# Three products of the own stage made at the end of the mix stage, and the last two stores left in flight across the stage border

## The chip, the cores and the metric

The kernel runs on the 8 cores of one Trainium2 chip: two dies of four cores, all running the same program on their own share. PE is TensorE (matrix products), PEld its weight loads, ACT is ScalarE, DVE is VectorE, POOL is GpSimd, and SP is SyncE, which issues the transfers. The metric is the device time of the slowest core, in microseconds: 1177.55 us as the median of 3 runs (1176.33 to 1177.65). One more execution was profiled; it took 1180.2 us, and the trace read here is that of its slowest core, core 6.

## The reference, cut to what matters

One layer: two recurrences side by side (a Mamba-2 scan and a gated delta rule) on projections of the normalised input, merged by gates, then a feed-forward block with a convolution. Everything is float32.

```python
D_MODEL, SEQ, N_META, DEC_BATCH, DEC_SEQ, CHUNK = 1024, 1024, 16, 8, 4, 64
D_INNER, SSM_HEADS, SSM_HEAD_DIM, SSM_GROUPS, SSM_STATE = 2048, 32, 64, 4, 128
GDN_HEADS, GDN_DK, GDN_DV, D_FF = 8, 128, 128, 2816

def mixer_block(x, ...):
    h = rmsnorm(x, norm_w)
    z, xbc, dt_raw, qkv, a_raw, b_raw, gate, mg_ssm, mg_gdn = split_cols(h @ w_in, IN_SIZES)
    xbc, new_ssm_conv = causal_dwconv(xbc, s_ssm_conv, ssm_conv_w)      # 4 taps over positions
    xbc = jax.nn.silu(xbc + ssm_conv_b)
    xs, Bm, Cm = split_cols(xbc, (D_INNER, SSM_GROUPS * SSM_STATE, SSM_GROUPS * SSM_STATE))
    dt = jax.nn.softplus((dt_raw + ssm_dt_bias).astype(f32))
    A = -jnp.exp(ssm_a_log.astype(f32))
    qkv, new_gdn_conv = causal_dwconv(qkv, s_gdn_conv, gdn_conv_w)
    qkv = jax.nn.silu(qkv)
    q, k = l2norm(q...) * (GDN_DK ** -0.5), l2norm(k...)
    g = -jnp.exp(gdn_a_log.astype(f32)) * jax.nn.softplus((a_raw + gdn_dt_bias).astype(f32))
    beta = jax.nn.sigmoid(b_raw.astype(f32))
    for n in segments:          # (16 meta tokens, 1024 prompt tokens) or (4 new tokens)
        y1, hs = ssd_segment(xs, Bm, Cm, dt, A, hs)      # h_t = exp(dt_t A) h_{t-1} + dt_t x_t B_t^T, y_t = h_t C_t
        y2, S = gdn_segment(q, k, v, g, beta, S)         # S_t = e^g_t (I - b_t k_t k_t^T) S_{t-1} + b_t k_t v_t^T, o_t = S_t^T q_t
    y_ssm = rmsnorm((y_ssm + ssm_d * xs) * silu(z), by group) @ w_ssm_out
    y_gdn = (rmsnorm(y_gdn, gdn_norm_w) * silu(gate)) @ w_gdn_out
    merged = jax.nn.sigmoid(mg_ssm) * y_ssm + jax.nn.sigmoid(mg_gdn) * y_gdn
    return x + merged @ w_o, hs, new_ssm_conv, S, new_gdn_conv

def conv_ffn(x, s_conv, norm_w, w_up, conv_w, conv_b, w_down):
    gt, up = split_cols(rmsnorm(x, norm_w) @ w_up, (D_FF, D_FF))
    gt, new_conv = causal_dwconv(gt, s_conv, conv_w)     # 3 taps
    return x + (jax.nn.silu(gt + conv_b) * up) @ w_down, new_conv

# run once on [meta tokens, prompt] from zero states and once on the 8 running sequences from theirs;
# returned: y = rmsnorm(x, norm_f_w) of both, and the ssm, conv, gdn and ffn states after them
```

## The kernel before, in words

Each core owns 128 prompt rows and one running sequence. To have the states ahead of its rows it projects all 1040 prompt positions (plus its 4 new tokens) itself for the channels that feed the recurrences, and only its own 138 rows for the rest. `program` runs five stages, each a block in which every engine has its own instruction stream and which ends for all engines together (the releaser shown as L92): `mix_phase`, `own_phase`, `prefix_phase`, `scan_phase`, `tail_phase`.

`mix_phase` normalises the input, keeps the own rows (`own_rows`, 8 x 138 columns), and makes 36 channel tiles of x, B, k and v over all positions, two tiles at a time (18 pairs), each pair by seven block products of a Strassen-Winograd scheme, in 6 PSUM banks `ps` and 2 banks `gps`. Each tile is joined in `U` (two sets of two tiles, alternating by pair), convolved in `Y`, and finished by ScalarE into `O` (L591, L592), which SyncE stores to the scratch tensor `projected` (`store`, L402). There is one `O` for each of the pair's two tiles, so ScalarE waits for the last store before it writes again. Behind the last pair, PE makes five "early" products (L161, from `early_w`, `w` and `temp`) for the last five gate tiles of the own stage. SyncE, once two of these are made, loads the own stage's first two weight tiles into the same place `c_first_w` (L421), stores the last two tiles, stores the new convolution rows (L426), and waits for all of that to land: its waits end the block.

`own_phase` makes 47 products u = 0 to 46 of a 1024 x 128 weight tile with the own rows: `full_product`, 8 steps along the contraction, seen as 16 matmuls of 128 x 138 each. The weights lie in a ring of 9 places; SyncE loads tile u + 9 when product u is made (`load`, L969), in program order with all its other transfers. PE writes product u into bank u mod 4 and first waits for

```python
                if u >= BANKS:
                    pe.wait_ge(evacuated, u - BANKS + 1)
```

The first 12 products are C and q tiles: ScalarE's `stage(u)` copies the product to `U` (L1097, L1098: the evacuation), then makes the first tap (L1105), which for u = 0 waits for the convolution constants `cw`, `cb`, `old` (L974 to L976); VectorE makes the other taps, and `finish(u - 1)` writes the result. Products 12 to 35 are z and gate tiles (L1182), 36 to 46 merge gates (L1190), stored by SyncE (L1000). Beside certain u stand side jobs (`side`): decay sums at u = 12 to 33, and the sizes of the k rows, which are read back from `projected` (`load_k`, L990) at u = 12 and 24 and squared by ScalarE at u = 16 and 29 (L1146).

## Time and profile before

| what | us |
|---|---|
| median of 3 runs | 1177.55 |
| profiled execution | 1180.2 |
| its span (first to last instruction, core 6) | 1178.0 |
| PE busy, share of the span | 1085.4, 92% |
| DVE, ACT, POOL busy | 731.1, 469.0, 353.5 |

The spans of the eight cores lie between 1166.3 and 1178.0 us, their mean granted TensorE clocks between 0.935 and 0.943 of full speed. A row of a timeline gives start, duration, engine, source line, operation, output and inputs by the program's names, shapes, and in brackets how long the engine was idle before it and what released it. Matmuls overlap, so the time for a run of them is read from start to start.

### The profile page before, as it was taken

The page shows a single profiled execution, that of the slowest core. Times are in us where ns is not written, and L with a number is a line of the kernel's source. Part 1 is how long each engine was busy: PE and PEld are TensorE (multiplying, and loading weights), DVE is VectorE, ACT ScalarE, POOL GpSimd, SP SyncE. Part 2 cuts the span into 40 slices and gives each one's busy share as a digit, 9 for nine tenths or more (in the row PEclk, how much of TensorE's full clock was granted, in tenths as well). Part 3 has the DMA queues.
Part 4 walks back from the last instruction along what each step waited for, and adds up shares of the span by engine and source line. Part 5 has one row for each costly group of instructions (what it writes and reads, how often), then busy time and mean ns, then how long its engine had stood idle before and what let it go on. Part 6 is the DMA issues. An engine that isn't in the chain of part 4 may idle for free. (4 is left out here: it accounts for less than half of the span.)

```text
span 1178.0 us, 22740 instructions; the slowest of 8 cores (1166.3 to 1178.0 us)
## 1 busy us (share of the span) xinstructions
PE 1085.4 (92%) x8533; PEld 1024.8 (87%) x8533; DVE 731.1 (62%) x1581; ACT 469.0 (40%) x1054; POOL 353.5 (30%) x414
## 2 busy tenths in 40 slices
PE   3579999999999997999979999999789898999997
PEld 2479999999999997889968888888579678999997
DVE  3887788757888784462147777777386863234421
ACT  3445554525554543553334334434335432022210
POOL 1054555524555641340042211222051530001100
PEclk9889999999999998778869999999887989999999
DMA  7013333332334328978643222340220026999970
GB/s 193 10 36 88 103 100 118 101 109 82 109 100 118 100 68 267 313 243 258 193 119 81 57 51 58 81 93 2 57 82 1 20 90 224 314 332 333 316 258 19
DMA packets 93556, 156.01 MB, mean 132 GB/s; under 512 B 18066, under 2 KB 57618, under 8 KB 92810
## 3 DMA queue, kind: packets, MB, share of 16 engines
q1 hardware_dynamic: 93450, 154.58, 42.6%
q8 instruction: 69, 1.13, 0.4%
q14 instruction: 37, 0.30, 0.1%
HBM read 130.06 MB, written 24.50 MB: 131 GB/s over the span
## 5 line engine op out<-in xcount | busy, mean ns | idle before, releaser
L488 PE MATMUL pps<-h_hi,pwh 128*128 128x262 f32 x1008 | 289.3, 287 | 20.1 <-DVE pwl L695 10.1
L488 PE MATMUL pps<-h_lo,pwh 128*128 128x262 f32 x1008 | 288.1, 286 | 0.0
L488 PE MATMUL pps<-h_hi,pwl 128*128 128x262 f32 x1008 | 287.7, 285 | 0.0
L488 PEld LDWEIGHTS pps<-h_hi,pwh 128*128 128x128 f32 x1008 | 192.5, 191 | 21.3 <-DVE pwl L695 10.5
L488 PEld LDWEIGHTS pps<-h_lo,pwh 128*128 128x128 f32 x1008 | 193.1, 192 | 0.0
L488 PEld LDWEIGHTS pps<-h_hi,pwl 128*128 128x128 f32 x1008 | 192.6, 191 | 0.0
L730 DVE SCALAR_TENSOR_TENSOR p_flat<-p_flat,p_cw 128x1047 f32<-128x1047 f32 x108 | 147.6, 1367 | 0.1
L1730 POOL TENSOR_TENSOR f_mats<-f_AT,c_levels 128x512 f32<-128x512 f32 x49 | 60.3, 1267 | 153.9 <-DVE f_AT L1674 153.9
L695 DVE TENSOR_TENSOR pwl<-pw,pwh 128x512 fp32r<-128x512 f32 x72 | 80.4, 1116 | 23.1 <-ACT pwh L557 22.8
L1706 DVE TENSOR_TENSOR f_D<-f_D,f_ps 128x128 f32<-128x128 f32 (+1 forms) x336 | 69.5, 269 | 40.2 <-PE f_ps L1557 39.8
L161 PE MATMUL o_ps<-c_own_rows,o_w 128*128 128x138 f32 x560 | 82.9, 319 | 0.0
L161 PEld LDWEIGHTS o_ps<-c_own_rows,o_w 128*128 128x128 f32 x560 | 81.6, 225 | 0.6
L580 ACT ACTIVATE p_flat<-p_flat,p_cb,p_cw 128x1047 f32<-128x1047 f32 x36 | 45.5, 1264 | 51.8 <-DVE p_flat L718 49.9
L868 POOL COPY p_new<-p_flat 128x3 f32<-128x3 f32 x36 | 42.5, 1182 | 75.3 <-DVE p_flat L720 75.3
L695 DVE TENSOR_TENSOR pwl<-ptemp,pwh 128x512 fp32r<-128x512 f32 x54 | 38.7, 717 | 42.1 <-ACT pwh L557 41.9
L569 ACT ACTIVATE p_flat<-pps 128x262 f32<-128x262 f32 x102 | 37.8, 384 | 62.9 <-PE pps L488 62.9
L842 POOL TENSOR_TENSOR ptemp<-pw 128x512 f32<-128x512 f32 x18 | 26.2, 1458 | 120.7 <-DMA pw<-in_w_in 119.5
L1616 ACT ACTIVATE f_TL<-f_D 128x128 f32<-128x128 f32 x140 | 35.7, 304 | 65.9 <-DVE f_D L1706 53.1
L557 ACT ACTIVATE pwh<-pw 128x512 fp32r<-128x512 f32 x72 | 45.1, 627 | 40.4 <-PE pps L488 40.1
L1540 PE MATMUL f_ps<-f_D,f_mats 128*128 128x128 f32 x336 | 49.2, 287 | 8.1 <-issue 4.7
L1555 PE MATMUL f_ps<-f_X,f_TL 128*128 128x128 f32 x280 | 56.5, 285 | 0.0
L1557 PE MATMUL f_ps<-f_TL,f_X 128*128 128x128 f32 x280 | 55.6, 281 | 0.0
(471 smaller groups left out, 2266.8 us busy)
## 6 DMA issues: line engine op xcount, KB each, us to landing
projected<-pO SPq DMA_DIRECT2D x36, 522.0 KB, 4.5
pw<-in_w_in SPq DMA_DIRECT2D x72, 256.0 KB, 4.6
o_w<-in_w_own SPq DMA_DIRECT2D x35, 512.0 KB, 8.1
c_first_w<-in_w_own SPq DMA_DIRECT2D x10, 512.0 KB, 8.7
c_xb<-projected SPq DMA_DIRECT2D x17, 256.0 KB, 4.4
f_kv<-projected SPq DMA_DIRECT2D x4, 1024.0 KB, 7.6
t_w<-in_w_up SPq DMA_DIRECT2D x8, 512.0 KB, 12.5
o_kl<-projected SPq DMA_DIRECT2D x2, 1792.0 KB, 11.8
```

Of the source, the lines that this page charges most:

```text
L161: ins = pe.matmul(out, w[:, k, :], x[:, k, :], start=begins and k == 0, stop=ends and k == n - 1)
L488: ins = pe.matmul(out, l[s % RING][:, k, :], r[b][:, j, k, :], start=(begins and k == 0 and a == 0), stop=(k == HK - 1 and a == 2), skip_g ...
L557: act.activation(placed(wh, s), weights_of(s), ACT.Copy).then_inc(w_hi.sem, 1)
L580: act.activation(Y[:, u, 0:UP], U[:, p % 2, u, 0:UP], ACT.Identity, bias=cb[:, m:m + 1], scale=cw[:, m, 0:1]).then_inc(first_tap[u].sem, 1)
L695: dve.tensor_tensor(placed(wl, s), weights_of(s), placed(wh, s).bitcast(F32), ALU.subtract).then_inc(w_lo.sem, 1)
L730: dve.scalar_tensor_tensor(out=Y[:, u, 0:UP], in0=U[:, p % 2, u, j:j + UP], scalar=cw[:, m, j:j + 1], in1=Y[:, u, 0:UP], op0=ALU.mult, op1 ...
L868: pool.tensor_copy(new[:, m, 0:3], U[:, p % 2, u, TP:TP + 3])
L1540: ins = pe.matmul(ps[0:c, XBANK + half, pair % 2 * P:pair % 2 * P + width(l)], mats[n % 2][0:c, l + 1, pair, :], both(n, 0, pair, l + 1), ...
L1555: pe.matmul(ps[0:m, CBANK + half, at], Dn[0:c, 1, 0, pair, 0:m] if end else TL[0:c, pair, 0:m], late(X[0:c, pair, :]) if end else X[0:c, p ...
L1557: ins = pe.matmul(ps[0:m, CBANK + half, at1], X[0:c, pair, 0:m], late(Dn[0:c, 1, 1, pair, :]) if end else TL[0:c, pair, 0:w], start=True, ...
L1706: ins = dve.tensor_tensor(to, to, change, ALU.subtract)
L1730: pool.tensor_tensor(mats[n % 2][0:c, l, :, :], AT[0:c, :, :], bmid(lev[0:c, l, :], HH), ALU.mult).then_inc(p_mat, 1)
```

## The change

The mix stage loads the own stage's weight tiles 0 to 2 into three of its buffers that are no longer used (`side`, and the two tiles of the `U` set of the pair before the last), ahead of the load into `c_first_w`, which now takes tiles 3 and 4. Behind the early products PE makes own products 0 to 2 into three of the mix stage's banks; they count on the own stage's semaphore `product`. The own stage's PE starts at product 3, with the ring shifted by three; everyone else still handles all 47. For this the PSUM banks become one tensor for the mix, own and prefix stages, and `O` and its store semaphores outlive the mix stage. The block of the mix stage now stores conv_new first, issues the last two stores behind it and does not wait for them; the own stage waits for them (SyncE before the first read of the k rows, VectorE before it writes `raw`, which now lies in `O` with `soft`, `logs` and `size`).

```diff
-        ps = ctx.enter_context(nc.psum_tensor("pps", [P, 6, 512], F32))
-        gps = ctx.enter_context(nc.psum_tensor("gps", [P, 2, 512], F32))
-
-        O = sb("pO", [P, 2, T])
...
+        head_w = [cut(side, 0, KD, P)] + [U[:, (LASTP - 1) % 2, u, 0:KD * P].rearrange("p (k n) -> p k n", n=P) for u in range(2)]
+        assert len(head_w) == HEAD
...
-        stored = Loads(nc, "p_stored", 2)
+        head_in = [nc.alloc_semaphore(f"p_head_in{n}") for n in range(HEAD)]
...
+            sp.dma_start(head_w[0], d["w_own"][0]).then_inc(head_in[0], 16)
+            for u in range(2):
+                sp.wait_ge(finished[u].sem, finished[u].at(LASTP - 1))
+                sp.wait_ge(new_got[u].sem, new_got[u].at(LASTP - 1))
+                sp.dma_start(head_w[1 + u], d["w_own"][1 + u]).then_inc(head_in[1 + u], 16)
             sp.wait_ge(early_product, 2)
-            sp.dma_start(early_w[:, :, :, :], d["w_own"][0:2].rearrange("u p k n -> p u k n")).then_inc(next_in, 16)
-            store(1, LASTP)
-            store(0, LASTP)
+            sp.dma_start(early_w[:, :, :, :], d["w_own"][HEAD:HEAD + 2].rearrange("u p k n -> p u k n")).then_inc(next_in, 16)
             for u in range(2):
                 sp.wait_ge(new_got[u].sem, new_got[u].at(LASTP))
             sp.dma_start(d["conv_new"], new[:, :, :]).then_inc(outputs_written, 16)
+            store(1, LASTP)
+            store(0, LASTP)
             sp.wait_ge(outputs_written, OUTPUTS["conv_new"])
-            for u in range(2):
-                sp.wait_ge(stored.sems[u], stored.at(LASTP))
             sp.wait_ge(early_kept, 1)
             sp.wait_ge(next_in, 16)
...
+            pe.wait_ge(joined[0].sem, joined[0].at(LASTP, 4))
+            for n in range(HEAD):
+                pe.wait_ge(head_in[n], 16)
+                full_product(pe, ps[:, n, 0:NPROJ], head_w[n], own_rows, True, True).then_inc(own_product, 1)
...
-        raw, soft, logs, size = (sb(f"o_{n}", [P, NCH, 48]) for n in ("raw", "soft", "logs", "size"))
+        raw, soft, logs, size = (O[:, n // 2, n % 2 * NCH * 48:(n % 2 + 1) * NCH * 48].rearrange("p (t h) -> p t h", h=48) for n in range(4))
...
+        ps, tps = banks[:, 0:BANKS, :], banks[:, BANKS:, :]
...
+        def place(u):
+
+            return (u - HEAD) % RAW
...
-                if u >= RAW:
+                if u >= HEAD + RAW:
                     sp.wait_ge(product, u - RAW + 1)
-                sp.dma_start(w[u % RAW][:, :, :], d["w_own"][u]).then_inc(w_in[u % RAW], 16)
+                sp.dma_start(w[place(u)][:, :, :], d["w_own"][u]).then_inc(w_in[place(u)], 16)
 
             sp.dma_start(con["ident"][:, :], d["masks"][:, MASK_AT["ident"]:MASK_AT["ident"] + P]).then_inc(kept_in, 16)
-            for u in range(FIRST, FIRST + 2):
-                load(u)
+            load(HEAD + FIRST)
             sp.dma_start(cw[:, :, :], d["own_conv_w"]).then_inc(consts_in, 16)
             sp.dma_start(cb[:, :], d["own_conv_b"]).then_inc(consts_in, 16)
             sp.dma_start(old[:, :, :], d["own_conv_old"]).then_inc(consts_in, 16)
-            for u in range(FIRST + 2, RAW):
+            for u in range(HEAD + FIRST + 1, HEAD + RAW):
...
-            for u in range(NU):
+            for u in range(HEAD, NU):
                 if u + RAW < NU:
                     load(u + RAW)
+                if u == K_AT[0]:
+                    for i in range(2):
+                        sp.wait_ge(stored.sems[i], stored.at(CT // 2 - 1))
                 if u in K_AT:
                     load_k(K_AT.index(u))
...
-            for u in range(NU):
-
-                if u >= FIRST:
-                    pe.wait_ge(w_in[u % RAW], 16 * (u // RAW + (u % RAW >= FIRST)))
+            for u in range(HEAD, NU):
+
+                if u >= HEAD + FIRST:
+                    pe.wait_ge(w_in[place(u)], 16 * ((u - HEAD) // RAW + (place(u) >= FIRST)))
                 if u >= BANKS:
                     pe.wait_ge(evacuated, u - BANKS + 1)
-                full_product(pe, ps[:, u % BANKS, 0:NPROJ], w[u % RAW], x, True, True).then_inc(product, 1)
+                full_product(pe, ps[:, u % BANKS, 0:NPROJ], w[place(u)], x, True, True).then_inc(product, 1)
                 side(u)
...
                 if u == RAW_AT:
+                    for i in range(2):
+                        dve.wait_ge(stored.sems[i], stored.at(CT // 2 - 1))
                     dve.wait_ge(rows_in, 80)
...
+            by_channel, own_rows, early_gates, first_w, O = (allocator(to_own, nc)(n, shape) for n, shape in (
+                ("c_by_channel", [P, TABLE_END]), ("c_own_rows", [P, KD, NPROJ]), ("c_early_gates", [P, EARLY, NTAIL]), ("c_first_w", [P, 2, KD, P]),
+                ("c_O", [P, 2, T])))
+            ps = whole.enter_context(nc.psum_tensor("c_ps", [P, 8, 512], F32))
+            stored, own_product = Loads(nc, "c_stored", 2), nc.alloc_semaphore("c_own_product")
+            mix_phase(nc, d, ones, scratch, by_channel, own_rows, early_gates, first_w, O, ps, stored, own_product, outputs_written)
```

`cut`, `full_product` and `store` are as before. The own stage's ScalarE, VectorE and GpSimd streams are otherwise unchanged.

## Rows read from the trace of the kernel before

**Rows 1.** Page, part 2: TensorE's granted clock in 40 equal slices, in tenths.
```profile
PEclk9889999999999998778869999999887989999999
```
**Rows 2.** Windows of core 6: busy us (x instructions) by engine, granted clock, DMA share, GB/s.
```profile
445.00:450.00 5.00, 5.00 (x46) 5.00 (x45) 4.90 (x4) 0.11 (x1) 1.50 (x4) 1.00 0.99 314
...
455.00:460.00 5.00, 1.21 (x5) 1.24 (x6) 0.88 (x2) 1.24 (x1) 1.03 (x11) 0.77 0.28 106
460.00:465.00 5.00, 5.00 (x26) 5.00 (x25) 0.20 (x1) 0.39 (x3) 0.00 (x0) 0.55 0.79 249
...
485.00:490.00 5.00, 5.00 (x28) 5.00 (x27) 0.97 (x3) 1.15 (x5) 0.43 (x3) 0.60 1.02 349
515.00:520.00 5.00, 5.00 (x28) 4.98 (x27) 2.08 (x2) 0.28 (x1) 0.00 (x0) 0.60 0.28 115
515.00:588.00 73.00, 72.55 (x487) 67.92 (x485) 16.32 (x35) 26.66 (x48) 0.00 (x0) 0.80 0.71 214
620.00:625.00 5.00, 5.00 (x40) 5.00 (x39) 3.94 (x12) 1.56 (x6) 0.00 (x0) 0.81 0.01 3
630.00:635.00 5.00, 5.00 (x42) 4.47 (x40) 4.50 (x17) 2.76 (x4) 0.00 (x0) 1.00 0.00 0
1050.00:1055.00 5.00, 5.00 (x46) 5.00 (x45) 1.64 (x7) 3.08 (x7) 0.43 (x3) 1.00 0.99 333
```
**Rows 3.** PE's timeline of core 6: start, us, instruction, count, idle time before and its releaser.
```profile
446.73 3.81 PE L161 MATMUL gps<-c_own_rows,pw 128*128 128x134 f32 x32
450.39 1.99 PE L161 MATMUL gps<-c_own_rows,ptemp 128*128 128x134 f32 x16
458.80 6.83 PE L161 MATMUL o_ps<-c_own_rows,c_first_w 128*128 128x138 f32 x32 [6.42 <-PEq L92]
465.45 16.03 PE L161 MATMUL o_ps<-c_own_rows,o_w 128*128 128x138 f32 x112
484.33 6.13 PE L161 MATMUL o_ps<-c_own_rows,c_first_w 128*128 128x138 f32 x32 [2.85 <-DMA c_first_w<-in_w_own]
490.29 4.70 PE L161 MATMUL o_ps<-c_own_rows,o_w 128*128 128x138 f32 x32
...
513.32 0.94 PE L1039 MATMUL o_tps<-o_adt,o_tri 128*128 128x320 f32 x2 [1.52 <-DVE o_adt L1229]
...
583.08 4.71 PE L161 MATMUL o_ps<-c_own_rows,c_first_w 128*128 128x138 f32 x32
```
**Rows 4.** SyncE's timeline of core 6 at the border: start and us of the issues.
```profile
438.12 5.59 SPq L402 DMA_DIRECT2D projected<-pO  x2
446.93 0.38 SPq L421 DMA_DIRECT2D c_first_w<-in_w_own  x1
...
454.27 0.38 SPq L426 DMA_DIRECT2D out_conv_new<-p_new  x1
...
461.62 0.43 SPq L976 DMA_DIRECT2D o_old<-in_own_conv_old  x1
```
**Rows 5.** DMA issues of 435 to 475 us: count, KB each, median us to landing.
```profile
c_first_w<-in_w_own SPq DMA_DIRECT2D x1, 1024.0 KB, 7.6
...
out_conv_new<-p_new SPq DMA_DIRECT2D x1, 108.0 KB, 3.3
...
o_old<-in_own_conv_old SPq DMA_DIRECT2D x1, 18.0 KB, 5.4
```
**Rows 6.** ScalarE's timeline of core 6 at the border and at the K rows.
```profile
452.67 1.07 ACT L591 ACTIVATE pO<-p_flat 128x1040 f32<-128x1040 f32 x1 [0.75 <-DMA projected<-pO]
...
458.76 1.28 ACT L1088 ACT_TABLE_LOAD   x1 [4.65 <-PEq L92]
...
467.35 0.50 ACT L1105 ACTIVATE o_Y<-o_U,o_cb,o_cw 128x138 f32<-128x138 f32 x1 [4.15 <-POOL o_U L1330]
...
467.92 0.16 ACT L1098 ACTIVATE o_U<-o_ps 128x4 f32<-128x4 f32 x1
...
508.85 3.19 ACT L1146 ACTIVATE o_kl<-o_kl 128x3584 f32<-128x3584 f32 x1 [3.15 <-DMA o_kl<-projected]
```

More of the change, by code:

```diff
@@ L205, with mix_phase @@
     "conv_new", "own_conv_new", "prompt_ssm", "prompt_gdn", "running_ssm", "running_gdn", "ffn_new", "y"))}
-def mix_phase(nc, d, ones, scratch, by_channel, own_rows, early_gates, early_w, outputs_written):
+HEAD = 3
+def mix_phase(nc, d, ones, scratch, by_channel, own_rows, early_gates, early_w, O, banks, stored, own_product, outputs_written):
     UW, UP = 3 + TP + 7 * NB, TP + 7 * NB
@@ L218, in mix_phase @@
         nw, eps, spare = sb("pnw", [P, KD]), sb("peps", [P, 1]), sb("pspare", [P, 4])
-        ps = ctx.enter_context(nc.psum_tensor("pps", [P, 6, 512], F32))
-        gps = ctx.enter_context(nc.psum_tensor("gps", [P, 2, 512], F32))
-        O = sb("pO", [P, 2, T])
+        ps, gps = banks[:, 0:6, :], banks[:, 6:8, :]
         xh = [sb(f"h_hi{b}", [P, 7, KD // 2, GW[b]], F32R) for b in range(2)]
@@ L894, in _, with own_phase @@
             get_new(LASTP)
-def own_phase(nc, d, ones, con, tab, lean, scratch, sums, by_channel, x, early_gates, first_w, first_kv, first_xb, own, gates_out, outputs_written):
+def own_phase(nc, d, ones, con, tab, lean, scratch, sums, by_channel, x, early_gates, first_w, O, banks, stored, product, first_kv, first_xb, own, gates_out,
+              outputs_written):
     NU, RAW, BANKS, FIRST, GATES = NOT + NMG - EARLY, 9, 4, 2, 4
@@ L930, in own_phase @@
         eps_set, early_done, early_out = sem("eps_set"), sem("early_done"), sem("early_out")
-        product, evacuated = sem("product"), sem("evacuated")
+        evacuated = sem("evacuated")
         old_put, first_tap, taps, finished, new_got, own_zeroed = (sem(n) for n in (
@@ L1337, in _, with prefix_phase @@
                                    base=-a * H, pattern=[[-1, H], [0, C]], channel_multiplier=1).then_inc(sel_made, 1)
-def prefix_phase(nc, tab, con, lean, scratch, sums, S, h, first_kv, first_xb, first_chunk):
+def prefix_phase(nc, tab, con, lean, scratch, sums, S, h, first_kv, first_xb, first_chunk, ps):
     c, HH, LEVELS = C, HG // 2, 7
@@ L3051, in program @@
                         ("c_kv0", [P, KT + VT, C]), ("c_xb0", [P, 4, HPG * PS // P + 1, C])))
-                    own_phase(nc, d, ones, con, tab, lean, scratch, sums, by_channel, own_rows, early_gates, first_w, first_kv, first_xb, own, gates, outputs_written)
+                    own_phase(nc, d, ones, con, tab, lean, scratch, sums, by_channel, own_rows, early_gates, first_w, O, ps, stored, own_product, first_kv, first_xb, own, gates,
+                              outputs_written)
                     to_own.close()
-                    prefix_phase(nc, tab, con, lean, scratch, sums, S, h, first_kv, first_xb, first_chunk)
+                    prefix_phase(nc, tab, con, lean, scratch, sums, S, h, first_kv, first_xb, first_chunk, ps)
                 sb = allocator(whole, nc)
@@ L3064, in program @@
                 used = nc.alloc_semaphore("t_used")
-                ps = whole.enter_context(nc.psum_tensor("c_ps", [P, 8, 512], F32))
                 scan_phase(nc, d, tab, con, scratch, sums, own, S, h, first_chunk, lent, tail_w, w_in, ps, used, outputs_written)
```

6 lines of the change are left out of this document (removed).

## The prediction

> **What bounds the kernel now.** I read the slices of the span first, for the stage in question. PE is busy nearly throughout, so its pace and its pauses set the time, and the only long stretch below full granted clock is slices 16 to 20, the own stage and its surroundings [rows 1]. Next the windows: the mix stage ends at clock 1.00, the border between mix and own stage (452 to 459 us) leaves PE almost idle, then the clock is 0.55, then 0.81 up to some point between 625 and 630 us [rows 2]. Then PE's own timeline, to see what each pause waits for [rows 3]: 6.42 us at the border, 2.85 us for product 9's weights (numbering the own stage's 47 products from 0), 1.52 us for a VectorE result; otherwise product follows product, seven (112 matmuls) in 16.03 us from 465.45, or 2.29 us each. The stage's last pair ends at 587.8. So up to 484 us the stage is paced by a queue of transfers, after that by PE at 0.81.
>
> The SyncE timeline with the landings says what ends the border [rows 4, 5]. The block's last wait is on the conv_new transfer, issued at 454.27 and landed 3.3 us later, at 457.6; the own stage's engines start at 458.76, so leaving a block costs 1.2 us. The next weights, issued at 446.93, had landed by 454.5.
>
> **Term 1, three products leave the own stage.** 3 x 2.29 = 6.9 us less on PE behind the point where the stage is PE-paced. In the mix stage they stand behind the five early products, at clock 1.00: those take 3.66 us a pair from start to start (446.73, 450.39) [rows 3], 1.83 each, 1.88 with 138 columns instead of 134, 5.6 us for three. Bounds: 5.6 here, 10 at the pace of the own stage's first pair (458.80 to 465.45, 6.65 us). They lie in the 6.42 us in which PE had nothing to do, if their weights are there.
>
> **Term 2, the border moves.** Their weights are 3 x 512 KB = 1.57 MB more in a queue that is already at 0.99 share and 314 GB/s in 445 to 450 us [rows 2]: 5.0 us (4.5 at the highest rate of these rows, 349; 6.3 at the lowest loaded one, 249). SyncE issues them directly after the two stores whose issues end at 443.7 [rows 4], so ahead of the next weights (446.93), in whose landing the block still ends. That transfer lands at 454.5 + 5.0 = 459.5 instead of 454.5; conv_new is now issued right behind it and the two last stores are no longer waited for. With 1.2 us the own stage starts at 460.7, against 458.76: +2.0. From below the bound is PE itself: early products end at 452.4, the heads at 458.0, start at 459.2, +0.4; from above 454.5 + 6.3 + 1.2 = 462.0, +3.2. I take +2.0, from the window nearest in time. The heads' weights land behind the store that frees ScalarE at 452.67 [rows 6], one each 1.7 us, so their products end near 458.7, before the border opens. The stores' order in front of them is kept, so ScalarE's last two tiles end as before.
>
> **Term 3, a pause that the border hid.** Own products 0 to 2 lie finished in banks 0 to 2. Product 3 takes bank 3; product 4 needs product 0's evacuation, which follows ScalarE's table load (1.28 us at the border) at once. Product 5 needs product 1's, and ScalarE reaches that only behind the first tap of tile 0, which waits for the conv constants: before, o_old is issued 2.86 us past the border, lands 5.4 us later at 467.0, the tap starts at 467.35 and product 1's evacuation ends at 468.08, 9.3 us past the border [rows 4 to 6]. Before, PE was then just past its slow first pair and product 2, and nothing waited. Now one weight load fewer stands ahead of the constants (0.45 us of issue), so this comes 8.8 us past the border, at 469.5, while products 3 and 4 end at 460.7 + 2 x 1.88 = 464.5. PE stands still for 5.0 us. What the clock does then is read from two rows: after 6.42 us idle a pair took 6.65 us, after 2.85 us idle 5.96 (484.33 to 490.29), against 4.58 in steady run. So products 5 and 6 take about 6.3, to 475.8; products 7 to 11 take 5 x 2.29 to 487.2. ScalarE, with the products waiting for it, stays ahead of PE from there.
>
> Product 12 takes the place of product 9, both the first load of the ring's second turn; before, its landing ended PE's 2.85 us pause at 484.3. Moved with the border it lands 2.0 later, at 486.3, just before PE comes. So product 12 starts at 487.2 where product 9 started at 484.33: +2.9 given back (+1.4 with the border at its lower bound, +4.1 at its upper). But PE no longer waits there, and the cold pair behind that wait costs 4.58 instead of 5.96: -1.4, or nothing if the load lands a little later than PE.
>
> **What is moved at no cost.** The K rows' load stands 12 weight loads behind load 9 before, 9 behind load 12 now; at the 1.5 us per 512 KB of 349 GB/s they land about 508.8 + 2 - 4.6 = 506 against 508.85, while PE is 5 us earlier. ScalarE's square of them (3.19 us) [rows 6], and behind it the evacuations of products 17 and on, can go at 509.5; PE wants the bank of 17 for product 21 near 513, so 3 us of cover are left and 0 is taken. The VectorE chain that PE waited 1.52 us for starts from a PE result and moves along. The new waits on `stored` (SyncE before the K rows, with loads and gate stores behind it; VectorE at product 12) ask for stores some 25 us old. Tiles laid into O, and one shared PSUM tensor, change no instruction.
>
> **Sum.** -6.9 + 2.9 - 1.4 = -5.4 us. The profiled execution, 1180.2 us with 1178.0 in its span, would become 1174.8; it lies 2.65 above the median of the runs shown, 1177.55, which becomes 1172.2. With the bounds above, -6.9 to -2.8, and some play in the pauses, this case spans 1169.5 to 1175.
>
> **Rivals.**
>
> *The clock stays full.* If the shorter pauses leave the own stage at 1.00, PE's work from 515 to 587.8, 73 us at 0.80 [rows 2, 3], shrinks by a fifth, 14.6 us: 1157.6. Ahead of that the queue and the VectorE chain hold the time. For it: the same line's products run at 1.00 before the border, and in the tail stage at 1050 us. Against: the 5.0 us pause of term 3 comes on all cores together, as the border's does, and behind the later pauses of the stage (0.60 in the rows at 485 and 515 us) the clock came back to no more than 0.81. The Trainium skill ("TensorE: Matmul & The Clock Gate", section "Seeing it yourself") tells of a peak-current limiter that takes a whole die to 13/16 of the clock and holds it while the load lasts; by that the stage stays at 0.81 and this rival falls. The trace agrees for the own stage (0.81) and not for the tail stage (1.00 with PE as full), so the rule doesn't settle it. Chance 0.13.
>
> *The queue takes it back.* At 249 GB/s the border moves by 3.2, and the two stores (1.07 MB), which before were done when the own loads came, stand ahead of the constants for another 2: they land at 470, product 1 is evacuated near 472.7, product 12 starts near 490.4, +6.1, and with a wait for its weights the cold pair remains: -6.9 + 6.1 = -0.8, 1176.8. For it: the queue is the stage's bound up to 484. Against: 455 to 460 us had a share of only 0.28 to fill. Chance 0.18.
>
> *The lower clock outlasts its stage.* The 0.81 holds some 40 us past the own stage's last product. The run of these products, from the early ones on, is now broken by a shorter pause; if the lower level stays d us longer in the prefix stage, where PE is busy throughout, that costs 0.19 d. It eats the gain at d = 28; with 60 us the time is 1183.6. Against: the release follows a light stretch that the change does not touch. Chance 0.09.
>
> The change does what it says in any of these; that the heads' weights come too late for the border is in term 2's upper bound.
>
> **How the numbers follow.** Forecast 0.60, full clock 0.13, queue 0.18, longer hold 0.09. A measurement of this kernel tells about 0.2%, 2.4 us, from no change. Faster by more: 0.13 + nearly all of the forecast (0.56) + 0.01 of the queue = 0.70; within: 0.04 + 0.16 = 0.20; slower: 0.09 + 0.01 = 0.10. The range runs from 1160, which leaves out most of the full-clock case, to 1179.5, which leaves out the longer hold.
>
> **What would show it.** Right: three products of 16 matmuls behind the early ones at 1.00; the own stage's first matmul near 460.7; after two products an idle time of some 5 us, ended by ScalarE's evacuation; clock near 0.5 after it, then 0.81; no idle time at the ring's second turn; last product 5 to 6 us earlier. Wrong: a start at or below 459, no pause after two products, 1.00 in the own stage, a wait for weights near 486, or the last product where it was.

## The result, and the profile after

The changed kernel takes 1172.94 us, median of 15 runs, against 1177.65 us of the kernel before beside it: ratio 0.9944, 95% interval 0.9922 to 0.9966. The forecast was 1172.2. The number agrees, the way to it only in part: two steps of the sum failed, and two of the rivals happened as well, each on some of the cores; that what was missed cancels is luck. The ratios compare only fast runs, which are picked by die, so that some runs with nothing but the 0.81 told of below drop out of them and the experiments are better read from pairs of cores and from medians.

The profiled execution took 1175.83 us. The first view is the page's row of granted clock (its slowest core, as in [rows 1]), the second the span and mean granted clock of each core:

```profile
PEclk8799999999999999888868999999988989999999
```
```profile
core 0: 1169.0 us, clock 0.943
...
core 4: 1173.8 us, clock 0.940
core 5: 1166.2 us, clock 0.942
core 6: 1152.5 us, clock 0.962
core 7: 1154.7 us, clock 0.962
```

The low stretch is still there and begins one slice later than in [rows 1] (at slice 17 instead of 16), but cores 6 and 7 have none and are done 11 to 21 us earlier. Over all traces of this case the 0.81 comes by pairs of cores (0-1, 2-3, 4-5, 6-7), on both cores of a pair within 1 us, each counted from its own start. So the slowest core, which is the metric, is a question of which pairs fall to 0.81, when, and for how long. On core 4 the windows show it (columns as in [rows 2]):

```profile
455.00:460.00 5.00, 1.44 (x13) 1.27 (x11) 0.04 (x1) 0.10 (x1) 0.11 (x1) 0.96 0.95 305
460.00:465.00 5.00, 5.00 (x30) 5.00 (x31) 1.04 (x2) 1.53 (x3) 0.92 (x11) 0.70 0.51 134
465.00:470.00 5.00, 2.30 (x20) 2.13 (x18) 2.08 (x6) 2.69 (x6) 1.13 (x7) 1.00 0.89 237
...
475.00:480.00 5.00, 5.00 (x44) 5.00 (x44) 4.38 (x13) 4.43 (x21) 2.40 (x12) 1.00 0.49 160
...
485.00:490.00 5.00, 0.00 (x0) 0.00 (x0) 0.00 (x0) 0.00 (x0) 4.76 (x2) 0.69 0.93 297
490.00:495.00 5.00, 4.52 (x26) 4.34 (x27) 0.00 (x0) 0.28 (x1) 4.85 (x2) 0.63 1.01 342
495.00:500.00 5.00, 5.00 (x40) 5.00 (x40) 1.69 (x3) 4.18 (x8) 4.86 (x2) 0.89 1.01 351
500.00:515.00 15.00, 15.00 (x104) 14.58 (x103) 4.96 (x8) 8.43 (x15) 1.99 (x1) 0.81 0.99 345
...
655.00:660.00 5.00, 5.00 (x37) 4.76 (x36) 3.94 (x12) 1.53 (x7) 0.00 (x0) 0.83 0.00 2
660.00:670.00 10.00, 10.00 (x82) 8.30 (x80) 7.35 (x29) 5.26 (x11) 1.63 (x2) 1.00 0.01 2
```

The border now leaves the clock at 0.70 in the window behind it (0.55 before), then it is 1.00 from 465 to 485, PE stands still from 482 to 490, and only behind this second restart it goes to 0.81, some 30 us later than before, and stays there to 660 (before: to between 625 and 630 [rows 2]). PE's timeline of the same core, to be laid beside [rows 3]:

```profile
450.51 2.05 PE L161 MATMUL c_ps<-c_own_rows,p_side 128*128 128x138 f32 x16
452.40 3.98 PE L161 MATMUL c_ps<-c_own_rows,p_flat 128*128 128x138 f32 x32
459.93 5.49 PE L161 MATMUL c_ps<-c_own_rows,c_first_w 128*128 128x138 f32 x32 [3.56 <-PEq L92]
468.12 2.13 PE L161 MATMUL c_ps<-c_own_rows,o_w 128*128 128x138 f32 x16 [2.70 <-ACT o_U L1114]
470.61 11.56 PE L161 MATMUL c_ps<-c_own_rows,o_w 128*128 128x138 f32 x96 [0.36 <-ACT o_U L1114]
490.48 3.71 PE L161 MATMUL c_ps<-c_own_rows,c_first_w 128*128 128x138 f32 x16 [8.31 <-DMA c_first_w<-in_w_own]
```

SyncE's issues of this core [rows 4]:

```profile
445.22 0.38 SPq L429 DMA_DIRECT2D c_first_w<-in_w_own  x1
445.69 0.42 SPq L432 DMA_DIRECT2D out_conv_new<-p_new  x1
449.06 2.37 SPq L405 DMA_DIRECT2D projected<-c_O  x2
459.89 0.35 SPq L985 DMA_DIRECT2D c_ident<-in_masks  x1
...
470.30 0.67 SPq L998 DMA_DIRECT2D o_masks<-in_masks  x1
471.02 1.19 SPq L983 DMA_DIRECT2D c_first_w<-in_w_own  x2
```

The three products stand where the change puts them, at 1.00 (450.51 to 456.38); the own stage starts at 459.93. Then 2.70 us go by for ScalarE's evacuation behind the conv constants, and 8.31 us for product 12's weights, issued at 471.02 behind the 1152 KB of masks and landed when PE starts again.

### The profile page after: what moved, and what is told of

It reads as the page before. It is cut to its first block and busy times, and to the rows that moved or that the text cites. A ratio compares the mean times of both kernels' runs of the same rounds, so it can differ in the third digit from the quotient of the medians.

```text
span 1173.8 us, 22743 instructions; the slowest of 8 cores (1152.5 to 1173.8 us)
## 1 busy us (share of the span) xinstructions
PE 1078.8 (92%) x8533; PEld 1017.6 (87%) x8533; DVE 719.9 (61%) x1581; ACT 468.7 (40%) x1054; POOL 355.1 (30%) x414
## 5 line engine op out<-in xcount | busy, mean ns | idle before, releaser
L494 PE MATMUL c_ps<-h_hi,pwh 128*128 128x262 f32 x1008 | 289.4, 287 | 19.9 <-DVE pwl L705 10.1
L494 PE MATMUL c_ps<-h_lo,pwh 128*128 128x262 f32 x1008 | 288.2, 286 | 0.0
L494 PE MATMUL c_ps<-h_hi,pwl 128*128 128x262 f32 x1008 | 288.1, 286 | 0.0
L494 PEld LDWEIGHTS c_ps<-h_hi,pwh 128*128 128x128 f32 x1008 | 192.7, 191 | 21.1 <-DVE pwl L705 10.5
L494 PEld LDWEIGHTS c_ps<-h_lo,pwh 128*128 128x128 f32 x1008 | 193.2, 192 | 0.0
L494 PEld LDWEIGHTS c_ps<-h_hi,pwl 128*128 128x128 f32 x1008 | 192.8, 191 | 0.0
L1724 DVE TENSOR_TENSOR f_D<-f_D,c_ps 128x128 f32<-128x128 f32 (+1 forms) x336 | 69.6, 270 | 42.6 <-PE c_ps L1575 42.3
L161 PE MATMUL c_ps<-c_own_rows,o_w 128*128 128x138 f32 x544 | 76.5, 309 | 3.1 <-ACT o_U L1114 3.1
L161 PEld LDWEIGHTS c_ps<-c_own_rows,o_w 128*128 128x128 f32 x544 | 75.2, 215 | 3.8 <-issue 3.4
L1573 PE MATMUL c_ps<-f_X,f_TL 128*128 128x128 f32 x280 | 57.7, 290 | 0.0
```

The costliest lines, as they stand in the source:

```text
L161: ins = pe.matmul(out, w[:, k, :], x[:, k, :], start=begins and k == 0, stop=ends and k == n - 1)
L494: ins = pe.matmul(out, l[s % RING][:, k, :], r[b][:, j, k, :], start=(begins and k == 0 and a == 0), stop=(k == HK - 1 and a == 2), skip_g ...
L1573: pe.matmul(ps[0:m, CBANK + half, at], Dn[0:c, 1, 0, pair, 0:m] if end else TL[0:c, pair, 0:m], late(X[0:c, pair, :]) if end else X[0:c, p ...
L1724: ins = dve.tensor_tensor(to, to, change, ALU.subtract)
```

## The experiments

**How the runs are counted.** A pair of cores counts as fallen when its mean granted clock over the execution lies between 0.93 and 0.955, as at 1.00 above that (fallen pairs lie near 0.94, the others near 0.96); its time is the span of its slower core. Pairs below 0.93, which the kernel before shows too, are not counted; in the one such pair that a trace holds (cores 6 and 7 of b_masks_late) the 0.81 is there twice, from 82 to 243 us and from 480 to 643. The fourth column of times is the median of the runs in which no pair lies below 0.93, with their number. The kernel before is the sum over the runs beside the experiments, on three chips: 110 of 115 pairs fall on that of the two with the masks late, a_stores_waited and a_no_heads, 30 of 31 on that of b_warm_both, a_filler_consts and a_best_filler, 105 of 106 on that of the other five. The chip of the changed kernel's 15 runs is not on record.

| kernel | pairs fallen | median of pairs at 1.00, us | median of fallen pairs, us | median of all runs, us | median without a pair below 0.93, us (runs) | ratio to before, 95% interval |
|---|---|---|---|---|---|---|
| before | 245 of 252 | 1163.7 (7 pairs) | 1171.5 | | 1176.7 (49) | |
| changed | 24 of 53 | 1154.7 | 1169.2 | 1172.94 | 1172.4 (11) | 0.9944 [0.9922, 0.9966] |
| b_masks_late | 41 of 43 | 1161.1 (2) | 1167.6 | 1171.54 | 1171.3 (8) | 0.9960 [0.9912, 1.0008] |
| a_masks_late | 8 of 40 | 1155.1 | 1170.1 | 1173.40 | 1164.9 (8) | 0.9903 [0.9852, 0.9954] |
| a_stores_waited | 24 of 46 | 1156.9 | 1172.6 | 1175.80 | 1175.5 (11) | 0.9949 [0.9903, 0.9995] |
| a_no_heads | 16 of 42 | 1161.6 | 1170.8 | 1176.33 | 1173.8 (8) | 0.9943 [0.9892, 0.9993] |
| b_warm_border | 29 of 46 | 1164.2 | 1175.3 | 1180.01 | 1179.9 (11) | 1.0025 [1.0006, 1.0045] |
| b_warm_both | 2 of 24 | 1164.7 | 1182.8 (2) | 1168.38 | 1168.4 (6) | 0.9898 [0.9852, 0.9943] |
| a_hold | 20 of 22 | 1154.6 (2) | 1166.5 | 1172.64 | 1172.5 (5) | 0.9956 [0.9939, 0.9973] |
| a_filler | 0 of 16 | 1154.0 | none | 1158.09 | 1158.1 (4) | 0.9844 [0.9824, 0.9864] |
| a_filler_past | 11 of 32 | 1158.1 | 1173.4 | 1175.19 | 1175.2 (8) | 0.9943 [0.9902, 0.9983] |
| a_best | 5 of 31 | 1151.5 | 1168.4 | 1162.11 | 1156.4 (7) | 0.9840 [0.9806, 0.9874] |
| a_filler_consts | 1 of 24 | 1154.2 | 1167.9 (1) | 1157.85 | 1157.8 (6) | 0.9829 [0.9773, 0.9884] |
| a_best_filler | 1 of 24 | 1154.0 | 1167.0 (1) | 1157.72 | 1157.7 (6) | 0.9827 [0.9766, 0.9888] |

### Is the queue the wait at the ring's turn? (b_masks_late, a_masks_late)

```diff
-            sp.dma_start(masks_raw[:, :], d["masks"][:, first:first + masks_raw.shape[1]]).then_inc(masks_in, 16)
...
                 if u + RAW < NU:
                     load(u + RAW)
+                if u == 14:
+                    sp.dma_start(masks_raw[:, :], d["masks"][:, first:first + masks_raw.shape[1]]).then_inc(masks_in, 16)
...
-                if u == SOFT_AT:
+                if u == 25:
                     act.wait_ge(masks_in, 16)
```

> The kernel before with the same edit of the masks alone. The prediction's term 3 holds product 9's wait (2.85 us) and the cold pair behind it (1.4 us) to be the queue's doing: both should go, and the border's 5 to 7 us stay, so that all cores still fall to 0.81 near 465 us: 1177.5 - 4.3 = 1173 to 1174. If the border's pause alone brings the fall to 0.81, every pair of cores falls; if the second pause has a share in it, some pairs stay at 1.00, and the slowest core is still in a pair that fell. Rival (the queue is no bound): 1176 to 1178.

> The changed kernel, with the 1.15 MB load of the masks taken from the head of the own stage's queue to behind the load of product 23, and ScalarE's casts of them moved with it. Theory (the transfers of the own stage set the ring's second turn): the queue ahead of product 12's weights loses what took about 8 us in the kernel before (landing 474.9 to 483.0), so PE's wait there, 1.5 to 8.3 us by core, falls below 1.5 us on all cores; on pairs of cores that then still fall to 0.81 the own stage ends 3 to 5 us earlier, but the 162 us of the low level then reach further into the prefix stage or start earlier, so the median is 1168 to 1172; if the fall to 0.81 is brought on by PE restarting after that wait, most pairs stay at 1.00 and the median is 1155 to 1160. Rival (the dense products bring the fall, whatever pause stands before them): the fall comes on as many pairs of cores as in the changed kernel, but some 10 us earlier, and the time is 1168 to 1173. Rival (the queue's length is set by the weights alone): the wait stays, time 1172 to 1174.

In both the wait for the ring's second turn shrinks: in the profiled runs to at most 1.9 us from 1.0 to 4.1 in the kernel before, to at most 1.05 us from 1.5 to 8.3 in the changed one. PE's timeline of core 4 of the kernel before with the masks late:

```profile
457.36 6.16 PE L161 MATMUL o_ps<-c_own_rows,c_first_w 128*128 128x138 f32 x32 [7.33 <-PEq L92]
463.35 15.97 PE L161 MATMUL o_ps<-c_own_rows,o_w 128*128 128x138 f32 x112
480.80 4.82 PE L161 MATMUL o_ps<-c_own_rows,c_first_w 128*128 128x138 f32 x32 [1.48 <-DMA c_first_w<-in_w_own]
```

The pair behind the wait takes 4.82 us, not the 6.13 of [rows 3]. Fallen pairs gain 3.9 us (1171.5 to 1167.6), close to the 4.3 that the prediction's two rows give, though the interval of the ratio still holds 1; 41 of 43 fall, at 465 to 466 us in the three counted pairs of the trace, so the second pause is not what brings it there. In the changed kernel the same edit lowers the falls to 8 of 40; the two of the profiled execution fall at 473 and 476. Most pairs thus stay at 1.00, as the theory has it, but its 1155 to 1160 was missed: without a fallen pair four runs took 1158.1 to 1162.4, and one or two such pairs made four others 1167.5 to 1174.9.

### What the parts of the change do (a_stores_waited, a_no_heads)

```diff
+            for u in range(2):
+                sp.wait_ge(stored.sems[u], stored.at(LASTP))
             sp.wait_ge(early_kept, 1)
```

> The changed kernel, with the mix block waiting again for its two last stores before the border. The prediction gives the crossing of the stores nothing of its own: the block ends in the landing of the next weights either way. By that the border moves by less than 1 us and the time is 1172 to 1174. Rival (the stores are what the border saved): their landing ends 2 to 3 us later than the weights', the own stage starts at 462 instead of 460, and the constants and product 12's weights come as much later: 1174 to 1176; with a longer border more pairs of cores fall to 0.81.

The rival was nearer, 1175.8, but not in the falls: 24 of 46 pairs are hardly more than 24 of 53. SyncE's timeline of core 2 of it:

```profile
450.44 2.58 SPq L405 DMA_DIRECT2D projected<-c_O  x2
463.65 0.33 SPq L987 DMA_DIRECT2D c_ident<-in_masks  x1
```

The own stage starts 22.1 us behind the first early product there, 18.8 on the same core of the changed kernel; over the eight cores it is 20.1 against 17.3. With the heads' weights ahead of them, the stores land behind the next weights (460.5 and 461.5 against 458.3 on core 4 of the changed kernel), so leaving them in flight is worth 2.8 us of border, and in the table 2.2 us on pairs at 1.00 and 3.4 on fallen ones. The prediction gave this part no term.

```diff
-HEAD = 3
+HEAD = 0
```

(The loads of the heads' weights go with it.)

> The changed kernel without its heads: all of the own stage's products are made in the own stage again, and the stores still cross the border. The prediction's sum gives 6.9 us to the three products, less the 2.0 by which their weights move the border; without them the border opens near 457 and the stage has three products more: 1175 to 1177, and every pair of cores falls to 0.81 as before. Rival (the crossing of the stores and the shorter border give the gain): 1171 to 1173.

The border's pause is 2.6 to 4.3 us, and against the expectation 26 of 42 pairs stay at 1.00. Against this kernel the heads are worth 6.9 us on pairs at 1.00 (1161.6 to 1154.7) and 1.6 us on fallen ones (1170.8 to 1169.2). Term 1 is there, but on the pairs that set the time most of it goes elsewhere. The expected 1175 to 1177 holds for the median of all runs alone; without a pair below 0.93 it is 1173.8. One row of PE on core 4, whose clock stays off 0.81 throughout, is to be kept in mind for what follows:

```profile
482.88 6.25 PE L161 MATMUL c_ps<-c_own_rows,c_first_w 128*128 128x138 f32 x32 [7.88 <-DMA c_first_w<-in_w_own]
```

That pause is longer than any of the borders before (5.2 to 7.2 us), and no fall follows.

### Is it the pause? (b_warm_border, a_hold, b_warm_both)

```diff
                 full_product(pe, early_place(n, 1), early_weights[n], own_rows[:, :, NPROJ - NTAIL:NPROJ], True, True).then_inc(early_product, 1)
+            pe.wait_ge(joined[0].sem, joined[0].at(LASTP, 4))
+            for n in range(3):
+                full_product(pe, ps[:, n, 0:NPROJ], own_rows[:, :, 0:P], own_rows, True, True)
```

> The kernel before, with three products of no use (48 matmuls on the own rows alone, no transfer) behind the early ones at the end of the mix stage; nothing else differs. They end at 458.0, before the border opens, so they take no time of their own. Theory (PE's 5 to 7 us without work at the border bring the 0.81): the pause shrinks to 1 to 2 us, most pairs of cores stay at 1.00 as in the changed kernel (there 29 of 53), and the time of the pairs that stay is that of the few such pairs of the kernel before, 1163 to 1166; the median is 1168 to 1173, and some run with no pair at 0.81 is below 1167. Rival (the dense products of the own stage bring it, and the changed kernel escapes by another part of the change, its shorter queue or fewer products): 96% of the pairs still fall and the median stays at 1174 to 1178.

PE's timeline of its slowest core, 3:

```profile
450.66 5.83 PE L161 MATMUL pps<-c_own_rows 128*128 128x138 f32 x48
457.55 4.01 PE L161 MATMUL o_ps<-c_own_rows,c_first_w 128*128 128x138 f32 x32 [1.06 <-PEq L92]
463.68 15.07 PE L161 MATMUL o_ps<-c_own_rows,o_w 128*128 128x138 f32 x112 [2.13 <-DMA o_w<-in_w_own]
485.78 6.53 PE L161 MATMUL o_ps<-c_own_rows,c_first_w 128*128 128x138 f32 x32 [7.02 <-DMA c_first_w<-in_w_own]
```

With the border filled the stage's first pair takes 4.01 us instead of 6.83 [rows 3], and no pair of this execution falls at 465 any more. But PE comes earlier to the ring's turn and waits longer there (4.4 to 7.8 us on the eight cores), and all pairs of this execution fall behind that restart, at 490 to 493. Fallen pairs now take 1175.3 instead of 1171.5: in the traces the way from the first early product to the own stage's last is 1.0 us longer than before, and that from there to the end of the prefix stage 2.9, under the later level. A filled pause alone made the kernel slower (ratio 1.0025), which neither theory had foreseen.

```diff
+            for n in range(8):
+                if n:
+                    pool.wait_ge(hold, n)
+                pool.memset(diff[:, :, :], 0.0).then_inc(hold, 1)
...
+            pe.wait_ge(hold, 8)
             for u in range(HEAD, NU):
```

> The changed kernel, with PE held back at the start of the own stage until GpSimd has made eight memsets of no use, some 3.5 us (the 128x504 memset of the kernel before took 534 ns); transfers and constants don't wait. Theory (the pause at the border decides): with 5 to 7 us of pause nearly all pairs fall to 0.81 again, at 465 to 470 instead of 472 to 501, and their time is 1167 to 1173, not 3.5 us above that of the changed kernel's fallen pairs (1169.2), since the early fall costs less; no run is below 1165. Rival (the border's length has no part in it): about half of the pairs still stay at 1.00, and since the hold is partly taken from the later waits for constants and weights the times are those of the changed kernel plus 0 to 3 us.

The opposite edit does the opposite: with PE held at the border (4.7 to 6.3 us of pause), 20 of 22 pairs fall. Core 0, the beginning of its own stage and the end of the level in the prefix stage:

```profile
460.00:465.00 5.00, 0.79 (x3) 0.79 (x4) 1.08 (x2) 1.63 (x3) 3.96 (x16) 0.55 0.60 134
465.00:470.00 5.00, 5.00 (x35) 5.00 (x34) 1.17 (x4) 1.73 (x5) 1.08 (x13) 0.76 0.96 245
470.00:475.00 5.00, 5.00 (x39) 5.00 (x38) 3.55 (x11) 4.68 (x21) 1.89 (x11) 0.85 0.96 315
...
630.00:635.00 5.00, 5.00 (x35) 3.56 (x35) 4.04 (x16) 0.77 (x2) 2.68 (x3) 0.82 0.08 12
635.00:640.00 5.00, 4.05 (x33) 3.77 (x32) 4.06 (x8) 1.38 (x4) 5.00 (x5) 1.00 0.95 240
```

The fall stands at 470 to 475 (465 to 470 was expected) and the level ends by 635, and fallen pairs are 2.7 us faster than those of the changed kernel (1166.5 against 1169.2), though PE was held back. Two things can make up for the delay, the earlier place of the level and a shorter wait at the ring's turn (under 1.7 us on six of the cores); the run does not part them.

```diff
+                if u == 8:
+                    for _ in range(3):
+                        for k in range(KD):
+                            pe.matmul(tps[:, 3, 0:NPROJ], x[:, k, 0:P], x[:, k, :], start=k == 0, stop=k == KD - 1)
```

> The kernel before with nothing of the change: three products of no use at the end of the mix stage and three more behind the own stage's product 8, where PE waits for product 9's weights (4.4 to 7.8 us with the border filled). Theory (PE's restart after a pause, not its load and not the change's transfers, brings the 0.81): all or nearly all pairs of cores stay at 1.00, at the 1160 to 1167 that such pairs take with the border alone filled, and the median is 1163 to 1168, 10 to 14 us under the kernel before though PE does six products more. Rival (the three products moved out of the own stage are what keeps the pairs at 1.00): 29 of 46 pairs fall as with the border alone filled, median 1175 to 1181.

This is b_warm_border with the second wait filled too. Core 6, its slowest:

```profile
451.85 5.83 PE L161 MATMUL pps<-c_own_rows 128*128 128x138 f32 x48
458.74 4.01 PE L161 MATMUL o_ps<-c_own_rows,c_first_w 128*128 128x138 f32 x32 [1.07 <-PEq L92]
465.64 14.86 PE L161 MATMUL o_ps<-c_own_rows,o_w 128*128 128x138 f32 x112 [2.89 <-DMA o_w<-in_w_own]
486.01 3.94 PE L161 MATMUL o_ps<-c_own_rows,c_first_w 128*128 128x138 f32 x32
```

No pause of over 2.9 us and no slow pair up to 490; 22 of 24 pairs stay at 1.00, where the kernel before has 1 of 31 on this chip. Five of the six runs take 1166.6 to 1168.6 us, the one with the two fallen pairs 1186.4, against 1177.4 for the six runs of the kernel before beside them without a pair below 0.93. Six products of no use were added and nothing was taken away. That rules out that only the moved products or a lighter load can keep the pairs at 1.00.

A pause alone is not enough for a fall, though. The same execution shows one on the same core:

```profile
512.43 1.02 PE L1042 MATMUL o_tps<-o_adt,o_tri 128*128 128x320 f32 x2 [4.61 <-DVE o_adt L1236]
```

On all eight cores PE waits 4.61 us for VectorE, ending between 506 and 513 us; the clock is at half behind it, then at 1.00. Pauses of 4.0 to 6.4 us at the own stage's end (this execution) and of 6.1 to 6.3 us in the scan stage (every core of every trace) are not followed by 0.81 either.

### The wait at the ring's turn in the changed kernel (a_filler, a_filler_past)

```diff
                 side(u)
+                if u == 11:
+                    for _ in range(3):
+                        for k in range(KD):
+                            pe.matmul(tps[:, 3, 0:NPROJ], x[:, k, 0:P], x[:, k, :], start=k == 0, stop=k == KD - 1)
```

(a_filler_past has 14 in place of 11.)

> The changed kernel, with three products of no use (48 matmuls, 5.6 us at clock 1.00) on PE behind product 11, where it otherwise waits 1.5 to 8.3 us for product 12's weights; the queue is as it was. Theory (PE's restart after this wait brings the falls at 491 to 501): they go, as with the masks late, and at most a fifth of the pairs fall, all of them near 472; pairs at 1.00 gain the slow matmuls behind the wait and lose what the filler takes beyond it, 1153 to 1158; median 1160 to 1172. Rival (PE's load brings the fall): more work without a pause makes at least as many pairs fall as in the changed kernel (24 of 53), median 1172 to 1176.

> The changed kernel with the same three products of no use three places later, behind product 14 instead of product 11: as much work for PE, but the wait for product 12's weights stands as it did. Theory (the restart after that wait brings the falls near 496): about half of the pairs of cores fall, as in the changed kernel (24 of 53, against none of 16 with the filler in the wait), and pairs at 1.00 are 2 to 6 us later than the changed kernel's 1154.7; median 1174 to 1179. Rival (the added products themselves, wherever they stand, keep the pairs at 1.00): at most a fifth of the pairs fall, median 1158 to 1165.

The same 48 matmuls, three places apart, on the same chip: in the wait, none of 16 pairs falls; behind it, 11 of 32, a third where about half was expected, with the other two numbers as foreseen (1158.1 on pairs at 1.00, median 1175.2). Core 2 of a_filler and core 4 of a_filler_past, each the slowest:

```profile
459.01 4.01 PE L161 MATMUL c_ps<-c_own_rows,c_first_w 128*128 128x138 f32 x32 [2.29 <-PEq L92]
466.13 16.42 PE L161 MATMUL c_ps<-c_own_rows,o_w 128*128 128x138 f32 x112 [3.10 <-ACT o_U L1118]
489.27 2.16 PE L161 MATMUL c_ps<-c_own_rows,c_first_w 128*128 128x138 f32 x16 [1.06 <-DMA c_first_w<-in_w_own]
```
```profile
467.54 15.69 PE L161 MATMUL c_ps<-c_own_rows,o_w 128*128 128x138 f32 x112 [4.35 <-ACT o_U L1118]
486.30 3.57 PE L161 MATMUL c_ps<-c_own_rows,c_first_w 128*128 128x138 f32 x16 [3.06 <-DMA c_first_w<-in_w_own]
```

In the second PE comes out of the wait at 0.66, is at 1.00 for some us, and falls; in the first it goes through at 1.00. The windows of both:

```profile
485.00:490.00 5.00, 3.70 (x19) 3.57 (x20) 0.35 (x1) 0.50 (x3) 4.76 (x2) 0.66 1.01 355
490.00:495.00 5.00, 5.00 (x47) 4.95 (x46) 1.01 (x3) 3.68 (x9) 4.85 (x2) 1.00 1.03 343
...
500.00:515.00 15.00, 15.00 (x103) 14.58 (x103) 8.00 (x9) 8.32 (x13) 3.22 (x1) 0.81 0.91 293
```
```profile
485.00:490.00 5.00, 3.94 (x34) 3.74 (x33) 0.00 (x0) 0.10 (x2) 4.76 (x2) 1.00 1.00 349
...
515.00:570.00 55.00, 54.30 (x425) 49.81 (x426) 15.35 (x35) 25.33 (x43) 0.00 (x0) 0.95 0.89 281
```

(first a_filler_past, then a_filler, whose window from 515 to 570 is at 0.95 where [rows 2] have 0.80). At 1158.09 us a_filler beats both kernels, 1.6% under the kernel before, and its own theory's 1160 to 1172.

### Versions that go further (a_best, a_filler_consts, a_best_filler)

```diff
-            sp.dma_start(con["ident"][:, :], d["masks"][:, MASK_AT["ident"]:MASK_AT["ident"] + P]).then_inc(kept_in, 16)
-            load(HEAD + FIRST)
             sp.dma_start(cw[:, :, :], d["own_conv_w"]).then_inc(consts_in, 16)
             sp.dma_start(cb[:, :], d["own_conv_b"]).then_inc(consts_in, 16)
             sp.dma_start(old[:, :, :], d["own_conv_old"]).then_inc(consts_in, 16)
+            load(HEAD + FIRST)
+            sp.dma_start(con["ident"][:, :], d["masks"][:, MASK_AT["ident"]:MASK_AT["ident"] + P]).then_inc(kept_in, 16)
...
-        RAW_AT, SOFT_AT, SUMS_AT, DECAY_AT, PARTS_AT, LEAN_AT = 12, 15, 19, 21, 24, 41
+        RAW_AT, SOFT_AT, SUMS_AT, DECAY_AT, PARTS_AT, LEAN_AT = 12, 15, 20, 21, 24, 41
```

a_best has this and the masks late; a_filler_consts this and the filler; a_best_filler all three, with two products in the filler and one more at the border.

> The changed kernel with the masks' load moved behind the load of product 23, the conv constants issued first of the own stage's loads, and the sums of the log decays (PE's wait on VectorE) one product later. Theory: the constants then land 2 us earlier, the pause behind products 3 and 4 (2.5 to 5.2 us with the masks late) shrinks to 0.5 to 3 us, the wait on VectorE from 4.6 to 2.7 us; with shorter pauses fewer than the 8 of 40 pairs fall and pairs at 1.00 take 1151 to 1153 instead of 1155; median 1155 to 1160. Rival (each pair falls by chance, whatever is left of the pauses): again a fifth to two fifths of the pairs fall, and since the slowest pair sets the time the median is 1165 to 1171.

> The changed kernel with the three products of no use behind product 11, the conv constants issued first, and the sums one product later; the masks where they were. Theory: no pair falls, as with the filler alone; the pause behind products 3 and 4 (1.3 to 4.3 us there) loses up to 2 us and the half-speed stretch behind it, so the median goes from 1158 to 1154 to 1157. Rival (what is gained ahead of product 12 is lost again in the wait for its weights, since the queue sets that landing): 1157 to 1159.

> The kernel with masks late, constants first and sums later, with one product of no use at the border and two behind product 11. Theory: the restarts that brought 5 of 31 pairs to 0.81 are gone, no pair falls, and the time is that of the former kernel's runs without a fallen pair, 1155 to 1157, or up to 2 us less. Rival (with the queue shortened PE reaches product 12 hardly waiting, so two products of no use cost their 3.8 us): 1157 to 1160, nothing below the filler alone (1158.1).

a_best is the fastest where no pair falls (1154.93 to 1156.4 in four runs), but 5 of 31 pairs still do, and one or two fallen pairs make a run 1168 to 1171: the theory's times without a fall, the rival's with one. In a_filler_consts the rival held: the constants brought nothing on top of the filler (1157.85 against 1158.09, on another chip, with overlapping intervals). a_best_filler isn't to be told from it, which is its rival too. In both one pair of 24 fell, where the theory had none. These two and a_filler are one result: about 1158 us.

## Why the prediction came out

**Term 1, the three products.** Their place and pace were right: 5.87 us at 1.00 on core 4 (450.51 to 456.38), 5.6 foreseen. On fallen cores the way from the first early product to the own stage's last is 6.3 us shorter (mean 137.6 us on cores 0 to 5, against 143.9 on the eight cores before); the sum had -5.4 there.

**Term 2, the border.** From the first early product to the start of the own stage the eight cores take 15.4 us on average before and 17.3 after: +1.9, forecast +2.0. That the stores would have held the border for 2.8 us more, had they been waited for, was not seen.

**Term 3 failed in size, and in what follows it.** The pause behind products 3 and 4 was 2.70 us on core 4 (1.3 to 3.8 on the eight), not 5.0: the evacuation came 8.1 us past the border instead of 8.8, and the two products took 5.49 us, not 3.76, as the clock was 0.70 behind the border. On core 4 the clock then did not go to half, as was read from the rows of longer pauses, but stayed at 1.00: products 6 to 11 took 11.56 us, so PE reached product 12 at 482.2 instead of 487.2. On cores 1, 6 and 7, where the pause was 3.6 to 3.8 us, half was there for 3.4 us.

**"No wait at the ring's second turn" failed.** It was there on every core, 1.5 to 8.3 us. The landing moved by 3.8 us (mean over the cores, from the first early product) where 2.0 was taken; on core 4, the latest of the eight, product 12 starts at 490.48. That this is the 490.4 of the rival "the queue takes it back" is chance, as the late constants on which the rival rests did not come (8.1 us past the border). a_masks_late shows the masks in that queue as the cause of the wait. And behind the pause comes what the prediction had for past: the fall to 0.81. A wait for weights near 486 and 1.00 in the own stage (cores 6 and 7) both stand in the prediction's own list of signs that it is wrong.

**"The lower clock outlasts its stage" happened,** with the price given to it. The level ends some 29 us later than before (657 to 660 on the six fallen cores against 628 to 631 on the eight before), 0.19 x 29 = 5.5 us, and on the fallen cores the way from the own stage's last product to the end of the prefix stage grows from 252.2 to 257.6 us, +5.4. The argument against it, that the release follows a light stretch which the change doesn't touch, was wrong: in all traces of this case the level lasts 158 to 165 us from its start (one pair of before: 180, from 449), so a later start is a later end; it did not last longer, as the rival had it, but began later. This is why fallen pairs gained only 2.3 us, 1171.5 to 1169.2, and most of why b_warm_border lost.

**"The clock stays full" happened too, by pairs.** 29 of 53 pairs stayed at 1.00; in the one run in which all four did the time was 1157.04, and the forecast of this rival was 1157.6. The argument "the pause comes on all cores together" held for the border before (245 of 252 pairs fell) and not for a border of 1.1 to 3.6 us. b_warm_both, a_hold, a_filler and a_filler_past show from both sides that the pauses at the border and at the ring's turn bring the fall there: with both filled it is rare, with the border lengthened nearly sure, and the same work behind the wait does not help. In the traces 25 of the 26 pairs that fall in this part do so 6 to 14 us behind the end of a wait of 2.9 to 8.3 us, at the border, at the constants or at the ring's turn. The one exception is cores 0 and 1 of the kernel before, which fall at 449 us with PE busy, 1 to 2 us ahead of the border's pause; core 0 there:

```profile
448.00:450.00 2.00, 2.00 (x18) 2.00 (x18) 1.96 (x2) 1.54 (x3) 0.00 (x0) 0.89 0.80 248
```

So the pause is not needed for every fall. Dense work, on the other hand, can go on long without one. In the mix stage of the kernel before (core 6) PE is busy without a break at 1.00,

```profile
100.00:430.00 330.00, 330.00 (x2730) 329.98 (x2729) 262.29 (x362) 167.92 (x296) 172.45 (x157) 1.00 0.34 102
```

and in the tail stage at 1050 us it is so with the DMA engines at 0.99 [rows 2].

**How these make 1172.9.** The slowest core sits in a fallen pair in nearly every run. Such a pair is 2.3 us faster than before, and there are fewer of them to draw the slowest from: all-fallen runs of before had 1176.7 where the single pair had 1171.5; runs of the changed kernel with one fallen pair had 1172.1, with three 1173.6. The forecast of -5.4 and the measured -4.7 are near each other by luck: what was missed on one side (a shorter pause, the clock at 1.00 up to 482 us, half of the pairs never at 0.81) was made up by what was missed on the other (the ring's turn, the prefix stage).

The Trainium skill ("TensorE: Matmul & The Clock Gate", section "Seeing it yourself") tells of a peak-current limiter that takes a whole die to 13/16 of the clock and holds it while the load lasts. The runs here agree on the level, 0.81, and differ on the rest: cores 4 and 5 at a mean of 0.94 beside 6 and 7 at 0.962 on one die, and a level that ends at 660 on core 4 with PE at 10.00 of 10 us busy in the window behind. The measurement decides.

What stays open: what makes one pair fall and another not behind like pauses, what the border and the ring's turn have that the waits on VectorE, the own stage's end and the scan stage lack, and what brought the one fall at 449. On cores 2 and 3 of the changed kernel waits of 4.0 and 3.9 us were followed by the fall, on cores 6 and 7 waits of 1.5 and 5.5 us were not, nor one of 7.9 us on core 4 of a_no_heads; and 5 of 31 pairs of a_best fall, whose pauses in the profiled execution, where none falls, are 1 to 5 us.

## What to carry to other kernels

Look at the clock of every core, not of the slowest alone: where cores of one program differ by a level of the clock, as here, the time is set by the level, and the change is to be judged by how many fall and where. A wait that PE meets early because its other waits got shorter can cost more than it did before; 48 matmuls of no use in such a wait were worth more here (14.9 us on top of the change, by the medians) than the change itself (4.7 us), and the same 48 behind the wait nothing; which waits are worth filling has to be tried, as waits of like length elsewhere in this kernel cost no such level. And when a stretch of lower clock has a fixed length, moving its start moves its end: ask which work stands under it then.

## What the runs showed of the hardware

The 0.81 level comes by pairs of cores, within 1 us on both, and lasts 158 to 165 us on all but one pair in the traces here, with waits of 4 us among that (core 0 of a_hold, behind 485 us). Its price differs with its place, by the medians of fallen pairs less those of pairs at 1.00 of the same kernel, some of which rest on few pairs: 7.8 us from 464 to 468 (before, one pair from 449; seven pairs at 1.00), 11.9 from 470 to 475 (a_hold, two pairs at 1.00), 11.1 from 490 to 493 (b_warm_border), 14.5 from 496 to 498 (changed).
